# The convolution's output projection and the second down projection with weights as the moving operand, split in high and low parts, on eight Trainium2 cores

## The chip, the cores and the metric

The program runs on all 8 cores of one Trainium2 chip. The time is the device time of the slowest core in microseconds (us). Each core has a matrix engine (TensorE, PE in the rows; its weight loads PEld), a vector engine (VectorE, DVE), an engine for activation functions (ScalarE, ACT), GpSimd (POOL), and SyncE (SP), which issues the transfers. Matmul results land in PSUM, which has 8 banks of 512 fp32 per partition; all else lies in SBUF with its 128 partitions.

## What is computed

Two layers of a model in fp32, on 1024 tokens of 1024 channels. The first block mixes by two recurrences (RWKV and gated linear attention), then a gated feed-forward network and a gated embedding. The second block is the place of the change:

```python
def short_conv_mixer(h, w_in, w_conv, w_out):
    bcv = h @ w_in
    gate_b, gate_c, v = jnp.split(bcv, 3, axis=-1)
    u = gate_c * v
    conv = lax.conv_general_dilated(u, w_conv[:, None, :], ...)   # 3 taps along the tokens
    return (gate_b * conv) @ w_out                                # conv_out

def second_block(x, c, ...):
    ...
    h = modulate(rms_norm_2(x, norm_gains[i, 0]), sh_m, sc_m)
    h = short_conv_mixer(h, ...)
    x = x + g_m[:, None, :] * rms_norm_2(h, norm_gains[i, 1])
    h = modulate(rms_norm_2(x, norm_gains[i, 2]), sh_f, sc_f)
    h = (silu(h @ w_gate) * (h @ w_up)) @ w_down                  # ffn2, ffn2_down
    x = x + g_f[:, None, :] * rms_norm_2(h, norm_gains[i, 3])
```

`rms_norm_2` divides each token by the root of the mean of its squares over the 1024 channels and multiplies with a gain per channel. `w_out` is 1024 by 1024, `w_down` 2816 by 1024.

## The kernel before

Up to about 615 us every core works on the mixers. The last part, `back_end`, gives each core 128 tokens (and 2 before them for the convolution). Tiles there are channels by tokens: 128 channels on the partitions, up to 131 tokens along the free axis, so that `h`, the sum that runs through the layers, is 8 such tiles (`KD` = 8). Its stages follow one another: `mix_out`, `embed`, `ffn1`, `ffn1_down`, `gate`, `conv_in`, `conv_out`, `ffn2`, `ffn2_down`. `Steps` lists every product of the last part in this order, and the pieces of weights that they use, 128 by 1024 fp32 (512 KB) each. `Ring` holds 18 pieces in `raw`; SP loads piece n as soon as the last step that uses piece n - 18 is done.

In `product` (L2495) a step makes one output tile: 128 by 128 weights are the stationary operand, an activation tile of some 128 tokens is the moving one, both fp32, over 8 row tiles (22 in the down projections). A full fp32 product leaves two records in the trace. Steps take turns on 6 banks of PSUM (`bank`); `taken` names the semaphore that frees one.

After `conv_out` and `ffn2_down`, ACT `drain`s each output tile: its square, and the tile times its gain to `y`. POOL adds the squares (`add_outputs`), PE multiplies the sums with a matrix of ones (`sum_of_outputs`), which puts each token's sum on all partitions, ACT takes the root, and DVE (`stage_end`) inverts it, scales `y` and adds it to `h`, two tiles at a time. Then ACT scales `h` to `x` for `ffn2` (`take_stream`) or SP stores `h`.

In `conv_in`, DVE makes the three taps and the gated result `mixed_conv` tile by tile; in `ffn2` it makes `inner` from the gate and up products (`inputs`), with ACT's Silu between (`gates`).

An earlier part of the kernel, the input projections, already uses products with fp32r operands: `Weights` copies weights to fp32r (high, L222), subtracts (low, L230), and `products` (L243) sums high x high, high x low and low x high.

Of the kernel before, what the change touches and what calls it, by code (L numbers as in the profile page):

```python
# [19 lines left out]
P = 128  # L20
# [2285 lines left out]
class Steps:  # L2306
# [5 lines left out]
    def __init__(self, dram):  # L2312
        self.first, self.tiles, self.pieces, self.last_use, self.count = {}, [], [], [], 0
# [6 lines left out]
        self.swiglu("ffn1", dram["ffn_gate"], dram["ffn_up"], dram["ffn_down"])  # L2320
# [33 lines left out]
    def swiglu(self, stage, gate, up, down):  # L2354
        self.mark(stage, 0)
        for j in range(NF):
            self.tile(gate[j])
            self.tile(up[j])
        self.project(stage + "_down", down)
# [28 lines left out]
def back_end(core, dram, mixed, gains, out, ring):  # L2388
# [6 lines left out]
    with ExitStack() as ctx:  # L2395
        def sb(name, shape):
# [3 lines left out]
        mixed_conv, embed, inner = sb("mixed_conv", [P, KD, BLK]), sb("embed", [P, KD, TOK]), sb("inner", [P, NF, TOK])  # L2400
# [6 lines left out]
                 "gated_made", "u_taken", "u_made", "v_taken", "u_gated", "u_cut", "taps", "w_taken", "conv_made")  # L2407
        (made, embedded, gate_taken, gate_made, up_taken, inner_made, drained, squared, added, summed, rooted, recip, scaled,
         joined, ones_set, x_made, shift_set, ple_gate, gated_made, u_taken, u_made, v_taken, u_gated, u_cut, taps, w_taken,
         conv_made) = (core.sem(f"be_{n}") for n in names)  # L2410
# [6 lines left out]
        OF_STREAM = (FFN1, CONV, FFN2)  # L2417
        BEFORE = [(sum(PIECES if q in OF_STREAM else KD for q in range(r)), sum(3 if q in OF_STREAM else KD - 2 for q in range(r)))
                  for r in range(8)]
# [13 lines left out]
        def sums(r):  # L2433
            return ps[:, BANKS_OF_TILES + r % 2, 0:width(r)]

# [24 lines left out]
        def taken(n):  # L2460
# [3 lines left out]
            if stage in ("mix_out", "ffn1_down", "conv_out", "ffn2_down"):  # L2464
                return drained, KD * ("mix_out", "ffn1_down", "conv_out", "ffn2_down").index(stage) + i + 1
# [7 lines left out]
        def _(sp):  # L2473
            for n in range(R, len(steps.pieces)):
                sp.wait_ge(made, steps.last_use[n - R] + 1)
                ring.load(sp, n)
# [7 lines left out]
        def _(pe):  # L2484
            def product(n, x_of, columns=TOK, ready=None):

                if n >= BANKS_OF_TILES:
                    pe.wait_ge(*taken(n - BANKS_OF_TILES))
# [10 lines left out]
            def sum_of_outputs(r):  # L2499

                pe.wait_ge(*adds_by(r, KD - 2))
                if r >= 2:
                    pe.wait_ge(rooted, r - 1)
# [4 lines left out]
            def sum_of_stream(r):  # L2508

                pe.wait_ge(*adds_by(r, 3))  # L2510
                if r >= 2:
                    pe.wait_ge(rooted, r - 1)
# [13 lines left out]
            def down(stage, nth, r):  # L2526
                for m in range(KD):
                    product(steps.first[stage] + m, lambda k: inner[:, k, cols(r)], width(r),
                            (lambda k: (inner_made, nth * NF + k + 1)) if m == 0 else None)
                sum_of_outputs(r)  # L2530
# [8 lines left out]
            down("ffn1_down", 0, FFN1_OUT)  # L2539
# [5 lines left out]
            for m in range(KD):  # L2545
                product(steps.first["conv_out"] + m, lambda k: mixed_conv[:, k], BLK,
                        (lambda k: (conv_made, k + 1)) if m == 0 else None)
            sum_of_outputs(CONV_OUT)
            from_x("ffn2", 2 * NF, FFN2, with_shift(FFN2))
            down("ffn2_down", 1, FFN2_OUT)  # L2550

        @block.scalar
        def _(act):
            def take_root(r):
                act.wait_ge(summed, r + 1)
# [30 lines left out]

            def gates(nth, r):
                for j in range(NF):
                    act.wait_ge(gate_taken, nth * NF + j + 1)
                    if nth * NF + j >= 2:  # L2590
                        act.wait_ge(inner_made, nth * NF + j - 1)
                    bias = {} if r == FFN1 else {"bias": gate_in[:, j % 2, TOK:TOK + 1]}
                    act.activation(gate[:, j % 2, cols(r)], gate_in[:, j % 2, cols(r)], ACT.Silu, **bias).then_inc(gate_made, 1)  # L2593

# [22 lines left out]
            drain("conv_out", CONV_OUT)  # L2617
            take_stream(FFN2, CONV_OUT)
            gates(1, FFN2)
            drain("ffn2_down", FFN2_OUT)  # L2620

        @block.gpsimd
        def _(pool):
            pool.memset(root[:, CONV % 2, TOK:TOK + 1], 1.0).then_inc(ones_set, 1)

            def add_outputs(r):
                for m in range(1, KD - 1):
                    pool.wait_ge(*squares_by(r, m))
                    if m == 1:
                        if r >= 2:  # L2630
                            pool.wait_ge(summed, r - 1)
# [5 lines left out]
            def add_stream(r):  # L2637
                for i in range(1, PIECES):
                    pool.wait_ge(*squares_by(r, i))
                    if i == 1:  # L2640
                        if r >= 2:
                            pool.wait_ge(summed, r - 1)
# [17 lines left out]
            add_outputs(CONV_OUT)  # L2660
            add_stream(FFN2)
            add_outputs(FFN2_OUT)

        @block.vector
        def _(dve):
            def invert(r):
                dve.wait_ge(rooted, r + 1)
                dve.reciprocal(root[:, r % 2, cols(r)], root[:, r % 2, cols(r)]).then_inc(recip, 1)  # L2668

            def stage_end(r):  # L2670
# [4 lines left out]
                dve.wait_ge(recip, r + 1)  # L2675
# [7 lines left out]
                def join(i):  # L2683
# [5 lines left out]
                            2 * KD if r == PLE else KD * ((MIX, FFN1_OUT, CONV_OUT, FFN2_OUT).index(r) + 1))  # L2689
# [6 lines left out]
            def inputs(stage, nth, r):  # L2696
                invert(r)
                dve.wait_ge(recip, r + 1)
                columns = cols(r) if r == FFN1 else with_shift(r)
                size, rs = columns.stop - columns.start, root[:, r % 2, columns]  # L2700
                for j in range(NF):
                    n = steps.first[stage] + 2 * j
                    dve.wait_ge(made, n + 1)
                    if nth * NF + j >= 2:
                        dve.wait_ge(gate_made, nth * NF + j - 1)
                    dve.tensor_tensor(gate_in[:, j % 2, columns], bank(n, size), rs, ALU.mult).then_inc(gate_taken, 1)  # L2706
                    dve.wait_ge(made, n + 2)
                    dve.tensor_tensor(up_in[:, j % 2, columns], bank(n + 1, size), rs, ALU.mult).then_inc(up_taken, 1)  # L2708
                    dve.wait_ge(up_taken, nth * NF + j + 1)
                    dve.wait_ge(gate_made, nth * NF + j + 1)  # L2710
# [3 lines left out]
                    else:  # L2714
                        dve.scalar_tensor_tensor(inner[:, j, cols(r)], up_in[:, j % 2, cols(r)], up_in[:, j % 2, TOK:TOK + 1],
                                                 gate[:, j % 2, cols(r)], ALU.add, ALU.mult).then_inc(inner_made, 1)
# [17 lines left out]
            for m in range(KD):  # L2734
# [3 lines left out]
                dve.tensor_tensor(own_u, bank(n, TOK + 1), rs, ALU.mult).then_inc(u_taken, 1)  # L2738
                dve.wait_ge(u_taken, m + 1)
# [210 lines left out]
```

## Time and profile before

| | us |
|---|---|
| median of 3 runs (1004.62 to 1005.04) | 1004.65 |
| profiled execution | 1000.75 |
| its span, core 0, the slowest (others 984.4 to 998.7) | 999.0 |
| PE busy in the span | 860.5 |
| DVE, ACT, POOL busy | 543.1, 316.1, 190.7 |

The times of instructions come from the one profiled execution, whose own time stands beside its span: 1.75 us lie outside the span. Busy shares of the whole span mix stages with different limits, so the rows below are taken stage by stage.

### The profile page before, as it was taken

How to read it: one execution, taken by the hardware profiler on the slowest of the kernel's cores; microseconds unless marked ns; L12 is line 12 of the kernel's file. 1: busy time of each engine (PE TensorE's matmuls, PEld its weight loads, DVE VectorE, ACT ScalarE, POOL GpSimd, SP SyncE). 2: the span in 40 equal slices, each digit the busy share in tenths (PEclk: the TensorE clock that was granted, in tenths of full speed). 3: DMA queues.
4: the chain of work that ended last, by engine and by line, in shares of the span. 5: the costliest groups of instructions: out<-in, count | busy, mean ns of one | idle time of the engine just before them, and what ended most of it. 6: DMA issues, size and time to landing. Idle time of an engine off the chain costs nothing. (4 is left out here: it accounts for less than half of the span.)

```text
span 999.0 us, 26134 instructions; the slowest of 8 cores (984.4 to 999.0 us)
## 1 busy us (share of the span) xinstructions
PE 860.5 (86%) x11360; PEld 816.9 (82%) x11360; DVE 543.1 (54%) x1152; ACT 316.1 (32%) x758; POOL 190.7 (19%) x219
## 2 busy tenths in 40 slices
PE   3886967589999976599999997499999879899997
PEld 3786966479999953489888896499999879899997
DVE  4758676747999859346777675422210355222201
ACT  6326774641222336323333323140001220311111
POOL 3100001001122323644656610010000010100000
PEclk9987989889999978567999999799999899999999
DMA  9434310234544400100000002999879869789850
GB/s 259 147 95 138 109 61 1 73 119 164 217 152 161 171 24 0 38 4 3 5 4 5 4 5 75 322 325 298 284 236 302 274 203 292 254 253 297 278 185 22
DMA packets 43093, 146.29 MB, mean 146 GB/s; under 512 B 4770, under 2 KB 7586, under 8 KB 42980
## 3 DMA queue, kind: packets, MB, share of 16 engines
q1 hardware_dynamic: 42980, 144.63, 44.0%
q8 instruction: 90, 1.47, 0.6%
q14 instruction: 23, 0.19, 0.1%
HBM read 144.08 MB, written 0.52 MB: 145 GB/s over the span
## 5 line engine op out<-in xcount | busy, mean ns | idle before, releaser
L2495 PE MATMUL be_ps<-be_x,be_raw 128*128 128x130 f32 (+2 forms) x1792 | 206.1, 277 | 7.2 <-ACT be_x L2581 7.0
L2495 PEld LDWEIGHTS be_ps<-be_x,be_raw 128*128 128x128 f32 x1792 | 204.8, 193 | 8.3 <-issue 6.6
L243 PE MATMUL gp_acc<-xn_hi,wg_high 128*128 128x390 f32 (+1 forms) x216 | 56.1, 346 | 36.1 <-DVE gp_work L256 18.0
L2668 DVE RECIPROCAL be_root<-be_root 128x130 f32<-128x130 f32 (+1 forms) x8 | 7.7, 962 | 133.3 <-ACT be_root L2556 133.3
L2495 PE MATMUL be_ps<-be_inner,be_raw 128*128 128x130 f32 (+1 forms) x704 | 79.0, 275 | 0.0
L2495 PEld LDWEIGHTS be_ps<-be_inner,be_raw 128*128 128x128 f32 x704 | 78.9, 191 | 0.0
L243 PEld LDWEIGHTS gp_acc<-xn_hi,wg_high 128*128 128x128 f32 x216 | 41.0, 212 | 40.5 <-DVE gp_work L256 18.9
L1221 POOL TENSOR_TENSOR mixer<-rp_edge 128x256 f32<-128x256 f32 (+1 forms) x22 | 29.1, 1338 | 176.2 <-DVE rp_edge L256 176.2
L243 PE MATMUL rp_acc<-xn_hi,wr_high 128*128 128x390 f32 (+1 forms) x256 | 61.7, 333 | 0.6 <-DVE rp_edge L256 0.6
L243 PE MATMUL rp_acc<-xn_lo,wr_high 128*128 128x390 f32 (+1 forms) x256 | 60.6, 329 | 0.0
L243 PE MATMUL rp_acc<-xn_hi,wr_low 128*128 128x390 f32 (+1 forms) x256 | 59.9, 326 | 0.0
L2593 ACT ACTIVATE be_gate<-be_gate_in 128x130 f32<-128x130 f32 (+1 forms) x44 | 15.7, 357 | 129.1 <-DVE be_gate_in L2706 129.0
L2569 ACT ACTIVATE be_square<-be_ps 128x130 f32<-128x130 f32 (+1 forms) x32 | 8.9, 278 | 146.4 <-PE be_ps L2495 146.4
L243 PE MATMUL gp_acc<-xn_lo,wg_high 128*128 128x390 f32 (+1 forms) x216 | 53.6, 334 | 0.0
L243 PE MATMUL gp_acc<-xn_hi,wg_low 128*128 128x390 f32 (+1 forms) x216 | 53.5, 333 | 0.0
L1836 PE MATMUL rw_ps<-rw_mx,rw_xt 64*64 64x32 f32 x1280 | 48.4, 227 | 5.4 <-DVE rw_mx L2127 4.7
L1836 PEld LDWEIGHTS rw_ps<-rw_mx,rw_xt 64*64 64x64 f32 x1280 | 44.4, 144 | 9.3 <-DVE rw_mx L2127 6.8
L1098 DVE SCALAR_TENSOR_TENSOR ada_part<-ada,c,ada_part 128x256 f32<-128x256 f32 x119 | 51.1, 482 | 1.3
L2708 DVE TENSOR_TENSOR be_up_in<-be_ps,be_root 128x130 f32<-128x130 f32 (+1 forms) x44 | 12.9, 293 | 61.6 <-PE be_ps L2495 61.6
L243 PEld LDWEIGHTS rp_acc<-xn_hi,wr_high 128*128 128x128 f32 x256 | 45.6, 200 | 0.8 <-DVE rp_edge L256 0.7
L243 PEld LDWEIGHTS rp_acc<-xn_lo,wr_high 128*128 128x128 f32 x256 | 45.9, 202 | 0.0
L243 PEld LDWEIGHTS rp_acc<-xn_hi,wr_low 128*128 128x128 f32 x256 | 45.2, 199 | 0.0
(334 smaller groups left out, 1679.2 us busy)
## 6 DMA issues: line engine op xcount, KB each, us to landing
be_raw<-in_ffn_gate SPq DMA_DIRECT2D x44, 512.0 KB, 5.1
be_raw<-in_ffn_up SPq DMA_DIRECT2D x44, 512.0 KB, 5.3
ada<-in_ada SPq DMA_DIRECT2D x34, 512.0 KB, 5.5
be_raw<-in_ffn_down SPq DMA_DIRECT2D x32, 512.0 KB, 4.9
be_raw<-in_conv_in SPq DMA_DIRECT2D x24, 512.0 KB, 5.1
rows<-in_ada SPq DMA_DIRECT2D x14, 512.0 KB, 7.0
wr_raw<-in_w_rwkv SPq DMA_DIRECT2D x14, 512.0 KB, 6.1
wg_raw<-in_w_gla SPq DMA_DIRECT2D x13, 512.0 KB, 6.7
```

The costliest lines, as they stand in the source:

```text
L243: mm = pe.matmul(acc[:, s % 2, b, 0:(last - first) * HB], part[:, s % 2, k], x[:, k, first * HB:last * HB], start=(k == 0 and part is self ...
L1098: dve.scalar_tensor_tensor(part, weights, self.c[:, k:k + 1], part, ALU.mult, ALU.add).then_inc(self.step, 1)
L1221: ins = pool.tensor_tensor(out_of(s, first, last), x[:, first:last, 0:BLK], x[:, first:last, 2:HB], ALU.add)
L1836: return pe.matmul(out, lhs, moving, start=start, stop=True, skip_group_check=True)
L2495: mm = pe.matmul(bank(n, columns), raw[:, piece % R, at * P:(at + 1) * P], x_of(k), start=(k == 0), stop=(k == len(tiles) - 1))
L2569: act.activation(square[:, r % 2, m, cols(r)], bank(n, width(r)), ACT.Square).then_inc(squared, 1)
L2593: act.activation(gate[:, j % 2, cols(r)], gate_in[:, j % 2, cols(r)], ACT.Silu, **bias).then_inc(gate_made, 1)
L2668: dve.reciprocal(root[:, r % 2, cols(r)], root[:, r % 2, cols(r)]).then_inc(recip, 1)
L2708: dve.tensor_tensor(up_in[:, j % 2, columns], bank(n + 1, size), rs, ALU.mult).then_inc(up_taken, 1)
```

## The change

In `conv_out` and `ffn2_down` the operands change places. The activations (128 channels by 128 tokens) become stationary, the weights move: one row block of weights, 128 input channels by all 1024 output channels, is one piece, and goes through as two lots of 512 columns. The output then has tokens on the partitions and lies in two banks of PSUM (4 and 5) for the whole stage. Both operands are split into an fp32r copy (high) and the rest (low); high x high, high x low and low x high are summed. ACT copies, DVE subtracts; weights have four buffers each (`DEEP`), in SBUF that earlier parts no longer use. The sum of squares per token is taken by ACT's square with an accumulator, the root and its inverse are one column. A diagonal matrix of the inverse roots is the moving operand of 8 products that turn the rows back to channels by tokens and scale them in the same step; DVE joins them to `h` from PSUM, one tile at a time. A piece of these two stages is released by DVE's subtraction, not by PE.

```diff
-        self.project("conv_out", dram["conv_out"])
-        self.swiglu("ffn2", dram["ffn2_gate"], dram["ffn2_up"], dram["ffn2_down"])
+        self.rows("conv_out", dram["conv_out"])
+        self.swiglu("ffn2", dram["ffn2_gate"], dram["ffn2_up"])
+        self.rows("ffn2_down", dram["ffn2_down"])
...
+    def rows(self, stage, weights):
+
+        self.mark(stage, 0)
+        for k in range(weights.shape[2] // P):
+            self.add_pieces([weights[:, :, k * P:(k + 1) * P].rearrange("m p c -> p m c")], weights.shape[0])
+            self.split.append(len(self.pieces) - 1)
+            self.add([(len(self.pieces) - 1, 0)])
...
+            def by_rows_of(stage, before, x_high, x_low, ready):
...
+                for k in range(count):
+                    pe.wait_ge(low_ready, before + k + 1)
+                    pe.wait_ge(*ready(k))
+                    at = (before + k) % DEEP
+                    sums_of = [(x_high, high), (x_high, low), (x_low, high)]
+                    order = [(n, *pair) for n in range(2) for pair in sums_of] if k == count - 1 else [
+                        (n, *pair) for pair in sums_of for n in range(2)]
+                    for i, (n, x_part, w_part) in enumerate(order):
+                        mm = pe.matmul(ps[:, ROWS_AT + n], x_part[:, k, :], w_part[:, at, n * 512:(n + 1) * 512],
...
+            def turn_rows(r):
+
+                pe.wait_ge(diagonal_made, BY_TOKEN.index(r) + 1)
+                for m in range(KD):
+                    at = m % 2 * BLK
+                    ins = pe.matmul(ps[:, m // 2, at:at + BLK], by_rows[:, m // 4, m % 4 * BLK:(m % 4 + 1) * BLK], diagonal[:, :],
...
+            def split_high(q):
+
+                piece = steps.split[q]
+                act.wait_ge(loaded[piece % R], 16 * (piece // R + 1))
+                if DEEP <= q < KD:
+                    act.wait_ge(made, steps.first["conv_out"] + q - DEEP + 1)
+                elif q >= KD + DEEP:
+                    act.wait_ge(made, steps.first["ffn2_down"] + q - KD - DEEP + 1)
+                act.copy(high[:, q % DEEP], raw[:, piece % R]).then_inc(high_ready, 1)
...
+                for n in range(2):
+                    act.wait_ge(rows_made, before + n + 1)
+                    act.activation(square[:, 1, 4 * n:4 * n + 4, 0:BLK], ps[:, ROWS_AT + n].rearrange("p (a t) -> p a t", a=4), ACT.Square, accum_out=of_token[:, n:n + 1]).then_inc(rows_squared, 1)
...
+            def split_low(q):
+                dve.wait_ge(high_ready, q + 1)
+                dve.tensor_tensor(low[:, q % DEEP], raw[:, steps.split[q] % R], high[:, q % DEEP].bitcast(F32), ALU.subtract
+                                  ).then_inc(low_ready, 1)
...
+                dve.tensor_scalar(diagonal[:, :], cst(core, "ident"), of_token[:, 3:4], None, ALU.mult).then_inc(diagonal_made, 1)
+                for m in range(KD):
+                    if m % 2 == 0:
+                        dve.wait_ge(turned, PIECES * (before // 2) + m // 2 + 1)
+                    at = m % 2 * BLK
+                    ins = dve.scalar_tensor_tensor(h[:, m, own], ps[:, m // 2, at:at + BLK], post_gain[r](m), h[:, m, own],
+                                                   ALU.mult, ALU.add)
...
-            stage_end(CONV_OUT)
+                if m >= KD - 3:
+                    split_low(m - KD + 3)
+            for q in (KD - 2, KD - 1):
+                whole_to_low(q)
+            for q in range(3, KD):
+                split_low(q)
+            rows_end(CONV_OUT)
```

On PE, from the end of `conv_in` to the first products of `ffn2`, there stood before (`be_raw` is the ring, `be_part` and `be_square` the squares):

```order
L2495 MATMUL be_ps<-be_x,be_raw 128x131 x176
L2495 MATMUL be_ps<-be_mixed_conv,be_raw 128x128 x64
L2504 MATMUL be_ps<-be_part,const 128x128
L2506 MATMUL be_ps<-be_square,const 128x128
L2495 MATMUL be_ps<-be_x,be_raw 128x129 x16
```

and now, with the last of 8 row blocks shown for one half of the columns (`be_high` and `be_low` are the split weights, `be_conv_high` and `be_conv_low` the split activations):

```order
L2567 MATMUL be_ps<-be_high,be_conv_high 128x512
L2567 MATMUL be_ps<-be_low,be_conv_high 128x512
L2567 MATMUL be_ps<-be_high,be_conv_low 128x512
L2580 MATMUL be_ps<-be_diagonal,be_by_rows 128x128 x8
L2524 MATMUL be_ps<-be_x,be_raw 128x129 x16
```

64 products of 128 columns have become 48 of 512, and 8 products with the diagonal stand where the two with ones stood.

On DVE, from the last gate work of `ffn2` to the end of the program, there stood before:

```order
L2715 SCALAR_TENSOR_TENSOR be_inner<-be_up_in,be_gate 128x128
L2668 RECIPROCAL be_root<-be_root 128x128
L2681 TENSOR_TENSOR be_y<-be_y,be_root 128x2x128 x2
L2686 TENSOR_TENSOR be_h<-be_h,be_y 128x2x128
L2681 TENSOR_TENSOR be_y<-be_y,be_root 128x2x128
L2686 TENSOR_TENSOR be_h<-be_h,be_y 128x2x128
```

and now, from the split of the third row block of `ffn2_down`:

```order
L2803 TENSOR_TENSOR be_low<-be_raw,be_high 128x1024
L2809 TENSOR_TENSOR be_inner_low<-be_whole,be_inner_high 128x128 x2
L2803 TENSOR_TENSOR be_low<-be_raw,be_high 128x1024 x19
L2815 COPY be_by_rows<-be_ps 128x512
L2817 TENSOR_TENSOR be_of_token<-be_of_token 128x1
L2818 COPY be_by_rows<-be_ps 128x512
L2820 RECIPROCAL be_of_token<-be_of_token 128x1
L2823 TENSOR_SCALAR be_diagonal<-const,be_of_token 128x128
L2828 SCALAR_TENSOR_TENSOR be_h<-be_ps,gains,be_h 128x128 x8
```

DVE, which had nothing in `ffn2_down` before its reciprocal, now has 19 subtractions of 1024 columns there, and its work behind the last product starts with two copies out of PSUM.

## Rows read from the trace of the kernel before

**Rows 1.** The page: busy share of engines in tenths, 40 slices of the span.
```profile
PE   3886967589999976599999997499999879899997
DMA  9434310234544400100000002999879869789850
```

**Rows 2.** The chain that ended last: start us, us, engine, tile and line.
```profile
813.02 53.91 PE be_ps L2495 x480
...
867.29 0.50 PE be_ps L2506 x2
...
870.34 0.41 ACT be_x L2581
...
870.88 5.73 PE be_ps L2495 x32
...
877.06 114.36 PE be_ps L2495 x1024
...
996.13 0.33 DVEq L2395
```

**Rows 3.** Windows of `conv_in`, `conv_out`, `ffn2`, `ffn2_down`: us, busy per engine, granted clock, DMA.
```profile
812.58:852.47 39.89, 39.89 (x357) 39.89 (x357) 23.91 (x78) 0.37 (x1) 0.00 (x0) 1.00 0.90 285
852.47:866.93 14.46, 14.46 (x132) 14.46 (x130) 0.97 (x4) 3.83 (x15) 2.88 (x7) 1.00 0.90 295
877.06:952.00 74.94, 74.94 (x673) 74.94 (x673) 20.76 (x65) 10.49 (x24) 0.00 (x0) 1.00 0.88 281
952.00:991.42 39.42, 39.42 (x355) 39.42 (x354) 0.65 (x2) 5.23 (x16) 2.61 (x6) 1.00 0.28 97
```

**Rows 4.** PE in time, products of L243: start us, us of the group.
```profile
323.58 0.72 PE L243 MATMUL rp_acc<-xn_hi,wr_high 128*128 128x390 f32 x3
324.15 0.64 PE L243 MATMUL rp_acc<-xn_lo,wr_high 128*128 128x390 f32 x3
...
334.67 0.64 PE L243 MATMUL rp_acc<-xn_hi,wr_low 128*128 128x390 f32 x3
```

**Rows 5.** Lines by operation: duration in ns, least, median and most.
```profile
L222 ACT CAST wr_high<-wr_raw x28: 599/616/627, 191.4 to 356.0; 128x512 fp32r<-128x512 f32 x28
L1200 ACT ACTIVATE mixer<-mixer x1: 1062/1062/1062, 268.5 to 268.5; 128x1024 f32<-128x1024 f32 x1
L483 DVE TENSOR_TENSOR gp_work<-gp_work x8: 424/1224/1226, 78.7 to 155.7; 128x1024 f32<-128x1024 f32 x6, 128x256 f32<-128x256 f32 x2
```

**Rows 6.** Lines by operation, shapes near those at a stage's end.
```profile
L416 ACT ACTIVATE by_token<-gp_side,const x2: 682/684/687, 42.3 to 42.9; 128x512 f32<-128x512 f32 x2
L665 DVE COPY mixer<-gs_ps_state x1: 692/692/692, 177.4 to 177.4; 128x512 f32<-128x512 f32 x1
L529 DVE RECIPROCAL by_token<-by_token x1: 195/195/195, 52.1 to 52.1; 128x16 f32<-128x16 f32 x1
L2751 DVE TENSOR_SCALAR be_conv<-be_u,vec x8: 286/286/286, 816.0 to 851.9; 128x128 f32<-128x128 f32 x8
L992 DVE SCALAR_TENSOR_TENSOR mixer<-mixer,gm_decay,gm_ps_k x8: 341/342/349, 192.1 to 208.2; 128x128 f32<-128x128 f32 x8
```

**Rows 7.** DMA packets in 640 to 650, 634 to 638, 994.8 to 999 us.
```profile
q1 hardware_dynamic: 926, 3.37, 99.4%
...
DMA packets 986, 1.21 MB, mean 303 GB/s; under 512 B 35, under 2 KB 909, under 8 KB 986
q1 hardware_dynamic: 986, 1.21, 98.9%
...
DMA packets 1088, 0.52 MB, mean 125 GB/s; under 512 B 64, under 2 KB 1088, under 8 KB 1088
q1 hardware_dynamic: 1088, 0.52, 43.2%
```

**Rows 8.** SP in time, issues of `ffn2_down`; the page, KB and median us to landing.
```profile
921.76 41.48 SPq L2378 DMA_DIRECT2D be_raw<-in_ffn_down  x24
...
be_raw<-in_ffn_down SPq DMA_DIRECT2D x32, 512.0 KB, 4.9
```

More of the change, by code:

```diff
@@ L2312, in __init__ @@
     def __init__(self, dram):
-        self.first, self.tiles, self.pieces, self.last_use, self.count = {}, [], [], [], 0
+        self.first, self.tiles, self.pieces, self.last_use, self.split, self.count = {}, [], [], [], [], 0
         self.project("mix_out", dram["w_out"])
@@ L2463, in taken @@
             i = n - steps.first[stage]
[L2464 to L2465 removed]
+            if stage in ("mix_out", "ffn1_down"):
+                return drained, KD * ("mix_out", "ffn1_down").index(stage) + i + 1
+            assert stage not in ("conv_out", "ffn2_down")
             if stage in ("ffn1", "ffn2"):
@@ L2474, in _ @@
             for n in range(R, len(steps.pieces)):
-                sp.wait_ge(made, steps.last_use[n - R] + 1)
+                if n - R in steps.split:
+                    sp.wait_ge(low_ready, steps.split.index(n - R) + 1)
+                else:
+                    sp.wait_ge(made, steps.last_use[n - R] + 1)
                 ring.load(sp, n)
@@ L2485, in product @@
             def product(n, x_of, columns=TOK, ready=None):
-                if n >= BANKS_OF_TILES:
+                if BANKS_OF_TILES <= n and not steps.first["ffn2"] <= n < steps.first["ffn2"] + BANKS_OF_TILES:
                     pe.wait_ge(*taken(n - BANKS_OF_TILES))
@@ L2538, in _ @@
             from_x("ffn1", 2 * NF, FFN1, every)
-            down("ffn1_down", 0, FFN1_OUT)
+            for m in range(KD):
+                product(steps.first["ffn1_down"] + m, lambda k: inner[:, k], TOK, (lambda k: (inner_made, k + 1)) if m == 0 else None)
+            sum_of_outputs(FFN1_OUT)
             for m in range(KD):
@@ L2544, in _ @@
             from_x("conv_in", 3 * KD, CONV, with_shift(CONV))
[L2545 to L2548, printed above, removed]
-            from_x("ffn2", 2 * NF, FFN2, with_shift(FFN2))
-            down("ffn2_down", 1, FFN2_OUT)
+            for n in range(BANKS_OF_TILES):
+                if (steps.first["conv_out"] - 1 - n) % BANKS_OF_TILES in (ROWS_AT, ROWS_AT + 1):
+                    pe.wait_ge(*taken(steps.first["conv_out"] - 1 - n))
+            by_rows_of("conv_out", 0, conv_high, conv_low, lambda k: (whole_low, k + 1))
+            for n in range(BANKS_OF_TILES):
+                pe.wait_ge(*taken(steps.first["conv_out"] - 1 - n))
+            turn_rows(CONV_OUT)
+            pe.sem_inc(made, 1)
+            from_x("ffn2", 2 * NF, FFN2, with_shift(FFN2))
+            for n in range(BANKS_OF_TILES):
+                if (steps.first["ffn2_down"] - 1 - n) % BANKS_OF_TILES in (ROWS_AT, ROWS_AT + 1):
+                    pe.wait_ge(*taken(steps.first["ffn2_down"] - 1 - n))
+            by_rows_of("ffn2_down", KD, inner_high, inner_low, lambda k: (whole_low, KD + k + 1))
+            for n in range(BANKS_OF_TILES):
+                pe.wait_ge(*taken(steps.first["ffn2_down"] - 1 - n))
+            turn_rows(FFN2_OUT)
         @block.scalar
@@ L2616, in _ @@
             take_stream(CONV, PLE)
-            drain("conv_out", CONV_OUT)
+            for q in range(KD):
+                if q >= KD - 3:
+                    split_high(q - KD + 3)
+                whole_to_high(q)
+            for q in range(3, KD):
+                split_high(q)
+            rows_end(CONV_OUT)
             take_stream(FFN2, CONV_OUT)
             gates(1, FFN2)
-            drain("ffn2_down", FFN2_OUT)
+            whole_to_high(KD + NF - 1)
+            for q in range(KD + 3, KD + NF):
+                split_high(q)
+            rows_end(FFN2_OUT)
         @block.gpsimd
```

145 lines of the change are left out of this document (107 added, 38 removed).

## Prediction

> **What bounds the kernel now.** I read the page first, then the chain that ended last, then each stage of the last part by itself. The page [rows 1] shows TensorE (PE) busy in nine tenths or more of nearly every slice of the last third, and the DMA engines busy in seven tenths or more of most of them until near the end. The reader is to see that two things could bind here, the matmuls or the loading of weights. The chain [rows 2] decides between them: from 813.02 to 866.93 us and from 877.06 to 991.42 us it is matmuls of one line, L2495, with no wait for a load in between. So each microsecond of matmul time taken from these stages is a microsecond of the kernel, until something else ends later. Between the stages stand two pieces that are no matmuls: 3.95 us from the last product of `conv_out` (866.93) to the first of `ffn2` (870.88), and 4.7 us from the last product of `ffn2_down` (991.42) to the last join (996.13).
>
> The windows [rows 3] give the two stages that the change touches. `conv_out` takes 14.46 us and `ffn2_down` 39.42 us, PE is busy throughout at a granted clock of 1.00, VectorE (DVE) does 0.97 and 0.65 us in them, ScalarE (ACT) 3.83 and 5.23 us. In terms of 128 input channels by all 1024 output channels (I call this a row block: 8 of them in `conv_out`, 22 in `ffn2_down`) that is 1.81 and 1.79 us each.
>
> **What the change costs and saves, step by step.**
>
> *Matmuls.* A row block was 8 products with full fp32 operands; it becomes 6 products with fp32r operands and 512 moving columns. The trace has no fp32r product of 512 columns. The nearest are those of L243, in threes of 390, 390 and 260 columns, each with its own weight load: from 324.15 to 334.67 us 22 such threes start [rows 4], 0.478 us each for 1040 columns, 0.46 ns a column. 512 columns then take 235 ns and a row block 1.41 us. From both sides: the supply below cannot go faster than DVE's 1.22 us a row block, so 1.25 us is the floor whatever PE can do; and the first three after work of another kind took 0.57 us (323.58 to 324.15), by which a row block that always began anew would take 1.68 us. I take 1.41, because it is the mean over a long run of products of the same kind. Thirty row blocks then take 42.3 us, with 0.2 us each for the end of the last product 42.7, against 14.46 + 39.42 = 53.9. **Saved: 11.2 us.**
>
> The Trainium skill ("TensorE: Matmul & The Clock Gate", section "Back-to-back issue gap") gives an isolated gap of N/2.4 + 2.5 ns, 216 ns for 512 columns; by it a row block would take 1.29 us and the 30 would save 14.9 us. For a three it gives 0.441 us where the row has 0.478, so I stay with the row.
>
> *The splits.* Each row block of weights (128 by 1024) is now copied to fp32r by ACT (high part) and subtracted by DVE (low part). ACT took 616 ns for a copy of 512 columns and 1062 ns for another function of 1024, DVE 1224 ns for two operands of 1024 [rows 5]. I use 1.06 and 1.22. Both are under 1.41, so neither sets the pace. The loop through the four buffers closes too: PE frees a buffer, ACT refills its high part (1.06), DVE its low part (1.22), PE uses it (1.41), with some 0.15 us of handing on 3.9 us, against 4 x 1.41 = 5.6 us. At the start: row blocks 0, 1 and 2 are split in the last three steps of the stage before, where DVE was busy 23.91 of 39.89 us (`conv_in`) and 20.76 of 74.94 us (`ffn2`) [rows 3]; 1.22 us more in a step of 5.4 or 3.6 us fits, and so do the copy and the subtraction of each activation tile. After PE's last product of that stage DVE still has the last gate work (some 0.7 us), the split of block 2, two small subtractions (0.3 each) and the split of block 3: block 3 is ready 0.7 + 1.2 + 0.6 + 1.2 = 3.8 us on, PE wants it at 3 x 1.41 = 4.2. After that DVE gains 0.2 us per block. Cost: nothing, and if DVE needed 1.41 us or more it would be the pace.
>
> *The end of each stage.* Sums of squares by GpSimd and two products with ones, root, reciprocal over 128 columns and the scaling are replaced. Counted from the last product, at T: the second ACT square over 512 columns from PSUM, priced as another function of that shape, 0.68 [rows 6]; DVE adds two columns, 0.15 (16 columns of a reciprocal took 0.20); DVE's second copy of 512 columns, 0.69, hides ACT's root of one column; reciprocal 0.2; the diagonal, a scaled identity of 128 columns, 0.29; two fp32 products, 0.72 (one alone took 0.50 until it landed [rows 2], the next adds 39.42 / 176 = 0.22); two joins of 128 columns from PSUM, 0.34 each. With 0.03 us for each handing on and 0.14 us into PE (estimates from the gaps between pieces of the chain) the first pair of tiles is joined at T + 3.7. Before `ffn2` ACT's first scaled tile (0.41 [rows 2]) and 0.14 us follow: PE starts at T + 4.25, before it was 3.95. That ACT's read of the accumulator costs nothing is a guess; if it costs as much as such a short operation (0.2), each end is 0.2 longer. The 16 products after that (5.73 us [rows 2]) wait for the scaled tiles and stay as they are: the joins come every 0.7 us, ACT's work on a pair takes longer. At the very end the eight joins follow one another, 0.7 us per pair, and the last is done at T + 5.75, before it was T + 4.7. **Lost: 0.3 + 1.05 us.**
>
> *Loading.* Same bytes, but each row block is gathered from 8 places, 512 bytes per run in place of 4 KB. From the DMA rows [rows 7]: 3.37 MB in packets of 4 KB used 99.4% of 16 engines for 10 us, 193 ns a packet; where most packets had 1 KB (874, with 77 of 4 KB) they took 55 ns; the 1024 packets of 512 bytes that store the output 28 ns. The line through the first two gives 32 ns for 512 bytes. A row block has 1024 of them: 1.8 to 2.1 us on 16 engines, against 1.55 before. The ring holds 18 pieces, and the first of `ffn2_down` is issued at 921.76 us [rows 8], 30.2 us before the stage begins [rows 3]. With 5 us from issue to landing, as such loads have now [rows 8], block k lands at -25.2 + 2.07 k us in the stage; the last (k = 21) at 18 us, and ACT wants it at 21 x 1.41 - 1.06 - 1.22 = 27.3 us. So the load is hidden as long as a piece takes less than 2.5 us. `conv_out` has more room still: its pieces are due from 822 on, and the first is split at about 842.
>
> *Sum:* 11.2 - 1.35 = 9.85 us less. The profiled execution took 1000.75 us (span 999.0), and would take 990.9. The three timed runs have their median at 1004.65, 3.9 us above it, for work that this change does not touch. **Forecast: 1004.65 - 9.85 = 994.8 us.**
>
> **The rivals.**
>
> *DVE sets the pace.* If an fp32r product of 512 columns takes 216 ns or less, a row block takes the 1.25 to 1.29 us that the splits allow: 30 x 0.12 to 0.16 us more saved, 990 to 991.2 us. For it: a three holds three weight loads and three operands of unequal length, here two products of equal length use one stationary tile in turn. Against: no row of L243 goes under 0.46 ns a column. Chance 0.13.
>
> *Splits late.* Should DVE need 1.5 us for a split and its wait, row blocks take 1.55 us, the gain is 30 x 0.24 - 1.35 = 5.9 us, 998.8 us. For it: one chain over three engines with a margin of 0.2 us per block. Against: DVE's rows of 1024 columns have their median and their longest within 2 ns [rows 5]. Chance 0.08.
>
> *Short runs (slower).* If a gathered piece takes over 2.5 us, PE waits for the last blocks of `ffn2_down`; each further 0.1 us costs 21 x 0.1 = 2.1 us, at 3.0 us (47 ns a packet) the gain is gone, and at 3.3 us the time is 1012 us. For it: no load in this trace gathers runs of 512 bytes from places far apart while all eight cores load. Against: the 1 KB loads kept 303 GB/s, 3.0 us would be 175 GB/s. Chance 0.07.
>
> The Trainium skill speaks for this rival ("DMA: Bandwidth & Descriptors", section "Latency and other measured facts"): copies whose rows lie 512 KiB apart reached 207 GB/s per direction. The eight runs of a `conv_out` block lie 512 KiB apart, those of `ffn2_down` 1408 KiB; by 207 GB/s a piece takes 2.53 us, an estimate that lies on the edge named above.
>
> *No gain to speak of.* The two ends grow by 3 to 5 us each (accumulator, handing on across five engines), 1001 to 1005 us; or every row block takes the 1.68 us named above, 1002.8 us. The prices are all from rows of like size, so 0.05. The forecast itself: 0.67.
>
> **How the numbers follow.** 0.2%, 2 us, is about what a measurement of this kernel can tell from no change. Forecast, first and second rival are all faster (0.88); of the third about 0.05 is slower, the rest and the fourth are spread over the bound. Faster 0.87, same 0.06, slower 0.07. Range: down to the first rival, 990.2; up past the second, 999.4. The forecast's own range, with 1.38 to 1.44 us a row block and ends of up to 0.4 us more, is 993.5 to 996.
>
> **What the profile will show.** Right: products of 512 columns about 235 ns apart, 1.41 us per row block, no wait of PE inside either stage; `conv_out` about 11.4 us, `ffn2_down` 31.2; 4.25 us from the last row product of `conv_out` to the first product of `ffn2`; 5.75 us from the last row product to the last join; packets of 512 bytes at 28 to 33 ns. Wrong: PE waiting for `low` inside the stages (splits), ACT waiting for a load (short runs), products at 215 ns (first rival), or a granted clock under 1.00 while they run.

## The result, and the profile after

The changed kernel takes 989.87 us (median of 4 runs, 989.09 to 991.75) against 1004.63 us (4 runs on the same chip): ratio 0.9861, 95% interval 0.9843 to 0.988, 12.1 to 15.8 us less. A later measurement gave 0.9868 (0.9834 to 0.9902). The profiled execution took 991.75 us, its span on the slowest core, 6, is 990.0 us. Some executions show a lower granted clock on one half of the chip or both and take 20 to 80 us longer; every time and ratio in this document leaves them out (2 of 11 executions of the kernel before and 3 of 7 of the last version below, on the same chip).

The program's time depends on when its slowest core begins the last part. That differs by 7 to 25 us between the cores of one profile, and the code up to there is the same in both kernels. So I compare stages, core by core: from the first product of `conv_out` to the end, the kernel before takes 146.4 to 147.0 us by core and the changed kernel 133.1 to 133.5. **13.2 to 13.9 us are the change's**; 9.85 were forecast.

The page's slices, PE, granted clock and DMA (before: [rows 1]):

```profile
PE   4886967579999977399999998499999879999997
...
PEclk9987989879999979576989999699999989999999
DMA  8434310224545510100000000798878958978992
```

The chain that ended last, core 6 (before: [rows 2]):

```profile
857.12 10.24 PE be_ps L2567 x45
867.38 0.70 ACT be_square L2674 x2
868.10 0.69 DVE be_by_rows L2815
868.94 0.60 DVE be_by_rows L2818
869.65 0.30 DVE be_diagonal L2823
870.08 0.70 PE be_ps L2580 x4
870.80 0.62 DVE be_h L2828 x2
...
877.28 75.04 PE be_ps L2524 x672
952.32 29.30 PE be_ps L2567 x129
...
984.34 2.75 PE be_ps L2580 x16
987.12 0.35 DVE be_h L2828
```

The path is still matmuls, then a chain over three engines at each end; no load is in it. Windows of core 6: `conv_in`, `conv_out`, idle, turning products, first 16 products of `ffn2`, `ffn2_down`, idle, turning products (before: [rows 3]; the columns are the same, clock behind the five engines):

```profile
811.76:856.87 45.11, 45.11 (x388) 45.11 (x389) 27.65 (x90) 8.54 (x22) 2.20 (x3) 0.97 0.83 242
856.88:868.02 11.14, 11.14 (x51) 8.90 (x49) 8.26 (x12) 5.99 (x9) 0.28 (x1) 1.00 1.00 366
868.02:870.08 2.06, 0.00 (x1) 0.03 (x1) 1.80 (x5) 1.02 (x4) 0.00 (x0) 1.00 1.03 416
870.08:872.10 2.02, 2.02 (x17) 1.97 (x18) 1.30 (x5) 0.66 (x3) 0.00 (x0) 1.00 1.01 402
871.99:876.83 4.84, 4.62 (x36) 4.24 (x35) 0.97 (x4) 3.13 (x11) 2.19 (x3) 1.00 0.13 50
952.07:982.28 30.21, 30.21 (x135) 24.68 (x133) 25.02 (x24) 22.47 (x25) 0.00 (x0) 1.00 0.67 166
982.28:984.34 2.06, 0.00 (x1) 0.03 (x1) 1.80 (x5) 1.02 (x4) 0.00 (x0) 1.00 0.00 0
984.34:987.08 2.74, 2.74 (x16) 2.45 (x16) 1.74 (x6) 0.00 (x0) 0.00 (x0) 0.70 0.14 39
```

`conv_out` takes 11.15 us for 14.46 and `ffn2_down` 30.21 for 39.42: PE is never idle in them, a row block takes 1.367 us in the mean (1.47 the first, 1.36 each from the third on). Behind each stage PE stands idle for 2.06 us. Then the same eight turning products take 2.02 us at a clock of 1.00, but 2.74 at 0.70. On core 1 it is the other end that is slow, and more so:

```profile
853.97:856.03 2.06, 0.00 (x1) 0.03 (x1) 1.80 (x5) 1.02 (x4) 0.00 (x0) 1.00 0.94 314
856.03:859.54 3.51, 3.51 (x17) 3.51 (x18) 1.83 (x6) 1.72 (x6) 0.00 (x0) 0.54 0.98 330
859.34:863.33 3.99, 3.99 (x35) 3.99 (x35) 0.61 (x3) 2.27 (x8) 2.18 (x3) 0.95 0.55 139
970.85:972.87 2.02, 2.02 (x16) 1.83 (x16) 1.30 (x5) 0.00 (x0) 0.00 (x0) 1.00 0.04 8
```

From the last row product to `ffn2`'s first, cores 0, 6 and 7 take 3.97 us, cores 4 and 5 4.75, cores 1 to 3 5.36 (before 3.96 on all). `ffn2`, from its first product to the first row product of `ffn2_down`, takes 80.08, 79.8 and 79.23 us on them (before 81.03 to 81.54).

The splits (before, the nearest shapes: [rows 5]) and the loads of the row blocks (before: [rows 7, 8]), by line with shapes, then the transfers in 930 to 940 us and in 920 to 975 us:

```profile
L2803 DVE TENSOR_TENSOR be_low<-be_raw,be_high 128x1024 fp32r<-128x1024 f32 x30 | 36.0, 1222 | 1.8
L2660 ACT CAST be_high<-be_raw 128x1024 fp32r<-128x1024 f32 x30 | 31.1, 1048 | 5.3 <-PE be_ps L2567 5.2
q1 hardware_dynamic: 4679, 2.36, 89.5%
be_raw<-in_ffn_down SPq DMA_DIRECT2D x22, 512.0 KB, 7.5
```

ACT idles for PE to free a buffer, never for a load: the supply runs ahead. A packet of 512 bytes takes 0.895 x 160 us / 4679 = 30.6 ns of one DMA engine, a row block 1.96 us of all 16; the 22 row blocks of `ffn2_down` land 2.03 us apart in the mean. The last of them lands 18.8 us into the stage, ACT takes it at 24.8 us.

### The profile page after: what moved, and what is told of

It is laid out like the page before. It is cut to its first block and busy times, and to the rows that moved or that the text cites. A ratio compares the mean times of both kernels' runs of the same rounds, so it can differ in the third digit from the quotient of the medians.

```text
span 990.0 us, 25695 instructions; the slowest of 8 cores (973.8 to 990.0 us)
## 1 busy us (share of the span) xinstructions
PE 854.7 (86%) x11084; PEld 802.2 (81%) x11084; DVE 583.3 (59%) x1220; ACT 346.8 (35%) x794; POOL 185.6 (19%) x207
## 5 line engine op out<-in xcount | busy, mean ns | idle before, releaser
L243 PE MATMUL gp_acc<-xn_hi,wg_high 128*128 128x390 f32 (+1 forms) x216 | 56.3, 347 | 34.7 <-DVE gp_work L256 17.0
L243 PEld LDWEIGHTS gp_acc<-xn_hi,wg_high 128*128 128x128 f32 x216 | 41.0, 212 | 39.0 <-DVE gp_work L256 18.0
L243 PE MATMUL rp_acc<-xn_hi,wr_high 128*128 128x390 f32 (+1 forms) x256 | 62.4, 336 | 0.7 <-DVE rp_edge L256 0.7
L243 PE MATMUL rp_acc<-xn_lo,wr_high 128*128 128x390 f32 (+1 forms) x256 | 60.5, 329 | 0.0
L243 PE MATMUL rp_acc<-xn_hi,wr_low 128*128 128x390 f32 (+1 forms) x256 | 60.2, 327 | 0.0
L243 PE MATMUL gp_acc<-xn_lo,wg_high 128*128 128x390 f32 (+1 forms) x216 | 53.9, 335 | 0.0
L243 PE MATMUL gp_acc<-xn_hi,wg_low 128*128 128x390 f32 (+1 forms) x216 | 53.0, 330 | 0.0
L243 PEld LDWEIGHTS rp_acc<-xn_hi,wr_high 128*128 128x128 f32 x256 | 46.3, 202 | 1.2 <-DVE rp_edge L256 0.8
L2847 DVE TENSOR_TENSOR be_up_in<-be_ps,be_root 128x130 f32<-128x130 f32 (+1 forms) x44 | 12.9, 293 | 57.6 <-PE be_ps L2524 57.6
L243 PEld LDWEIGHTS rp_acc<-xn_lo,wr_high 128*128 128x128 f32 x256 | 45.8, 202 | 0.0
L243 PEld LDWEIGHTS rp_acc<-xn_hi,wr_low 128*128 128x128 f32 x256 | 45.5, 200 | 0.0
L243 PEld LDWEIGHTS gp_acc<-xn_lo,wg_high 128*128 128x128 f32 x216 | 40.9, 211 | 0.0
L243 PEld LDWEIGHTS gp_acc<-xn_hi,wg_low 128*128 128x128 f32 x216 | 40.2, 207 | 0.0
L2524 PE MATMUL be_ps<-be_inner,be_raw 128*128 128x130 f32 x352 | 39.6, 274 | 0.0
```

Source lines behind the costliest of these rows:

```text
L243: mm = pe.matmul(acc[:, s % 2, b, 0:(last - first) * HB], part[:, s % 2, k], x[:, k, first * HB:last * HB], start=(k == 0 and part is self ...
L2524: mm = pe.matmul(bank(n, columns), raw[:, piece % R, at * P:(at + 1) * P], x_of(k), start=(k == 0), stop=(k == len(tiles) - 1))
```

## The experiments

**One part alone.** `conv_out` changed, `ffn2_down` as before:

```diff
-        self.rows("ffn2_down", dram["ffn2_down"])
+        self.project("ffn2_down", dram["ffn2_down"])
...
-            rows_end(FFN2_OUT)
+            stage_end(FFN2_OUT)
```

> Only conv_out in the new form; ffn2_down, its drains and its end as before. First theory (terms of the forecast): 14.46 us become 11.5 and the gap behind grows by 0.3, so 2.7 us less than before, and ffn2 takes its 81 us. Second theory (a reading of the changed kernel's trace: conv_out 11.15 us, and the first products of ffn2 faster because the granted clock does not fall as far there): 14.45 to 11.15, gap and ffn2 together 0.4 to 1.0 us less, so 3.7 to 4.3 us less in all, on every core. If the ffn2 part belongs to the last stage (its splits, its pieces), ffn2 is back at 81 us here.

Core 0, `conv_out`, `ffn2`, `ffn2_down`:

```profile
848.22:859.37 11.15, 11.15 (x51) 8.91 (x49) 8.27 (x12) 5.99 (x9) 0.28 (x1) 1.00 0.98 318
863.34:943.50 80.16, 79.94 (x709) 79.56 (x709) 21.71 (x69) 13.63 (x35) 2.19 (x3) 1.00 0.83 273
943.50:982.97 39.47, 39.47 (x356) 39.47 (x354) 0.65 (x2) 5.25 (x16) 2.61 (x6) 1.00 0.30 98
```

From `conv_out` to the end 142.2 to 142.8 us by core: 3.6 to 4.3 us less than the 146.4 to 146.5 that six of the eight cores took before. The second theory holds: what `ffn2` gained comes from the end of `conv_out`. The program's ratio, 0.9927 (0.99 to 0.9953), is 4.7 to 10 us less, more than either theory says; the time at which the slowest core begins the last part is in it, so it cannot tell 2.7 from 4.

**What a product costs.** Each product of 512 columns as two of 256:

```diff
-                        mm = pe.matmul(ps[:, ROWS_AT + n], x_part[:, k, :], w_part[:, at, n * 512:(n + 1) * 512],
+                        for half in range(2):
+                            to = slice(half * 256, half * 256 + 256)
+                            mm = pe.matmul(ps[:, ROWS_AT + n, to], x_part[:, k, :], w_part[:, at, n * 512 + half * 256:n * 512 + half * 256 + 256],
```

> Each product of 512 columns as two of 256. If a product costs its columns alone (0.445 ns each), a row block stays at 1.367 us and ffn2_down at 30.2 us. If it costs 0.417 ns a column and 15 ns more for being a product (which gives 228 ns for 512), 12 products take 1.46 us, ffn2_down 32.2 us, conv_out 11.9. If each product waits for its own weight load (188 ns in the trace), a row block takes 2.26 us and ffn2_down 49.6.

```profile
851.93:863.68 11.75, 11.75 (x99) 11.55 (x97) 8.27 (x12) 6.02 (x9) 0.27 (x1) 1.00 0.99 331
947.73:979.65 31.92, 31.92 (x267) 31.72 (x265) 25.11 (x24) 22.55 (x25) 0.00 (x0) 1.00 0.59 152
```

48 more products cost 0.60 us, 132 more 1.71: 12.5 to 13 ns each. So a product costs 12.9 ns and 0.420 ns a column (228 - 12.9 over 512). As a test, the same two numbers give the threes of L243 as 3 x 12.9 + 1040 x 0.420 = 476 ns, where the row has 478 [rows 4]. The weight loads, recorded as 188 to 192 ns each, overlap one another: they too start 120 ns apart, and no product waits for one.

**What sets the pace.** One of the three sums of products left out:

```diff
-                    sums_of = [(x_high, high), (x_high, low), (x_low, high)]
+                    sums_of = [(x_high, high), (x_high, low)]
```

> Left out: the product of the low part of the activations with the high part of the weights, so 4 products per row block, 0.91 us of PE. If PE sets the 1.367 us now, the pace falls until DVE's split sets it: 1.222 us and a handing on of 0.03 to 0.1 us, 1.25 to 1.32 us a block, ffn2_down 26 to 27.5 us, conv_out about 10. If the splits set it already (rival: 1.367 is DVE's pace with its waits), ffn2_down stays at 30 us. If neither (loads), it stops on a load and ACT is seen to wait for it.

Core 0, the two stages, and who waited for DVE's split:

```profile
853.09:862.75 9.66, 9.04 (x35) 5.43 (x33) 8.26 (x12) 5.58 (x8) 0.27 (x1) 1.00 1.00 328
947.40:972.73 25.33, 24.94 (x91) 14.86 (x89) 23.76 (x24) 22.02 (x24) 0.00 (x0) 1.00 0.75 189
...
  PEld be_ps L2567: 10.9, 26
```

PE sets the pace in the changed kernel; without its third part DVE does. DVE's splits then start 1.135 us apart though each is recorded as 1.22, since one begins before the other's record ends. So the margin of the changed kernel is 0.23 us per row block, not the 0.15 of the records. The floor is 25.3 us, below my bounds of 26 to 27.5.

**The buffers.** `DEEP = 2`, then `DEEP = 3`:

> Two buffers in place of four for the high and the low weights. By the forecast's loop (PE frees a buffer, ACT refills, DVE refills, PE uses it: 3.9 us by its prices, 3.8 by the prices measured since: 1.05, 1.22, 1.37 and 0.15 for handing on), a row block then takes 1.9 to 1.95 us, ffn2_down 40 to 43 us, conv_out 13.5 to 15, and the gain of the change is gone. Rival: the splits are far enough ahead for two buffers; then 30.2 and 11.15 us stay. The loop that this measures, divided by 4, says how far four buffers are from binding.

> Three buffers. Two buffers gave 2.0 us per row block, a loop of 4.0 us; by that three give 1.34 us, just under PE's 1.367, and ffn2_down stays at 30.2 to 30.5 us, conv_out at 11.15 to 11.3. If the loop is not shared out evenly (DVE, which also splits the activations, comes late at the start of a stage), each stage loses up to 1 us there and keeps its pace behind it.

Two buffers, core 2, both stages:

```profile
848.05:863.51 15.46, 12.48 (x51) 8.44 (x49) 8.71 (x12) 7.24 (x10) 0.28 (x1) 1.00 1.01 329
947.57:991.80 44.23, 34.66 (x135) 23.11 (x133) 25.47 (x24) 23.27 (x25) 0.00 (x0) 1.00 0.42 109
```

Three buffers, core 1, `conv_out` with 0.4 us of idle PE, and what PE's longer waits in both stages were for (us, times):

```profile
855.99:867.25 11.26, 10.87 (x48) 8.33 (x46) 8.67 (x12) 6.69 (x10) 0.19 (x1) 1.00 1.01 341
...
  DVE be_low L2803: 0.6, 4
```

With two, pairs of row blocks follow one another every 4.1 us, 2.05 us a block, and the gain is gone (1001.5 us in a single run). With three, `ffn2_down` takes 30.56 to 30.63 us and `conv_out` 11.26 to 11.30: 0.5 us lost, a little more than the first theory allowed. It is not lost at the start, as the other theory had it: the first four row blocks follow one another as with four buffers, those behind them 1.36 to 1.41 us apart. The loop is 4.1 us (forecast 3.9), so four buffers have room for 1.03 us a block where PE needs 1.36, and three, at 1.37, fall just short.

**Loading.** The two matrices lie in memory as row blocks, 4 KB per partition in one run:

```diff
-            self.add_pieces([weights[:, :, k * P:(k + 1) * P].rearrange("m p c -> p m c")], weights.shape[0])
+            self.add_pieces([weights[k].rearrange("p (m c) -> p m c", m=KD)], KD)
```

> The two weight matrices lie in memory as row blocks, 4 KB per partition in one run, in place of 8 runs of 512 bytes. If loading is hidden, as forecast, conv_out stays at 11.15 and ffn2_down at 30.2 us, with 193 ns packets in place of 31 ns ones. If the short runs cost something elsewhere (they take DMA engines from the pieces of ffn2 or from the start of the stages), ffn2 or the stages become shorter by 0.3 us or more.

Core 6, packets and time to landing in 880 to 920 us, and `conv_out`:

```profile
DMA packets 3222, 11.79 MB, mean 295 GB/s; under 512 B 354, under 2 KB 354, under 8 KB 3219
...
be_raw<-in_ffn_down SPq DMA_DIRECT2D x9, 512.0 KB, 4.6
837.70:848.85 11.15, 11.15 (x57) 9.49 (x57) 9.46 (x16) 5.35 (x7) 0.27 (x1) 1.00 0.97 338
```

Pieces of `ffn2_down` land after 4.6 us (5.0 those issued behind them) in place of 7.5, and no stage changes by more than 0.03 us. The short runs cost time, all of it hidden. (This one run took 997.0 us: its slowest core began the last part at 649.5 us, that of the changed kernel's profile at 644.2.)

**The diagonal.** The rows scaled by DVE behind the root, turned with the identity:

```diff
-                dve.tensor_scalar(diagonal[:, :], cst(core, "ident"), of_token[:, 3:4], None, ALU.mult).then_inc(diagonal_made, 1)
+                for n in range(2):
+                    dve.tensor_scalar(by_rows[:, n], ps[:, ROWS_AT + n], of_token[:, 3:4], None, ALU.mult).then_inc(diagonal_made, 1)
```

> DVE scales the rows by the inverse root as it copies them out of PSUM, and PE turns them with the identity; no diagonal, no copies ahead of the root. First theory: the copies of the shipped kernel lie partly under ACT's squares and root, so here one scaled copy (0.69 us) comes behind the root where the diagonal (0.29) stood, and the copy that stood between sum and inverse is gone: PE starts to turn at T + 2.3 us in place of T + 2.06, each end 0.25 us longer. Rival: the diagonal is worth a whole copy, 0.7 us per end. Second rival: nothing or a gain, since the chain loses one copy.

Core 5: idle and turning products, at the end of `conv_out` and of `ffn2_down`:

```profile
863.92:866.29 2.37, 0.00 (x1) 0.02 (x1) 1.21 (x4) 1.02 (x4) 0.00 (x0) 1.00 1.03 418
866.29:868.31 2.02, 2.01 (x17) 1.97 (x18) 1.81 (x6) 0.64 (x3) 0.00 (x0) 1.00 1.00 404
978.52:980.89 2.37, 0.00 (x1) 0.02 (x1) 1.21 (x4) 1.02 (x4) 0.00 (x0) 1.00 0.00 0
980.89:984.20 3.31, 3.30 (x16) 3.16 (x16) 2.36 (x7) 0.00 (x0) 0.00 (x0) 0.55 0.13 40
```

The diagonal is worth 0.31 us an end (2.37 for 2.06), near the 0.25 of the first theory. What the theory missed: at the program's end all eight cores now show a lower clock (three of eight did in the changed kernel's profile), with 3.08 to 3.45 us for the turning products, so that `conv_out` to the end takes 134.3 to 135.0 us, 1.1 to 1.8 more than the changed kernel's.

**The clock.** Products that nothing reads while PE would be idle, in the changed kernel, and in the kernel before:

```diff
             def turn_rows(r):
 
+                kept = conv_high if r == CONV_OUT else inner_high
+                for i in range(8):
+                    pe.matmul(ps[:, 7], kept[:, 0, :], high[:, (len(steps.split) - 1 if r == FFN2_OUT else KD - 1) % DEEP, 0:512], start=True, stop=True)
```

> Ahead of the eight products with the diagonal, 8 products of 512 columns (1.82 us) whose result nothing reads, while PE would sit idle for 2.06 us. First theory: the granted clock falls because PE sits idle there. Then it stays at 1.00 on all cores at both ends, the eight products take 2.02 us everywhere (now 3.51 us at one end or 2.74 at the other, by core), the gap behind conv_out is 3.97 us on all cores, and the program is 0.3 to 0.6 us shorter. Rival: the clock falls for what went before, the idle time has no part in it; then the same cores show the same slow eight products, and the time is within 0.2 us.

```diff
             sum_of_outputs(CONV_OUT)
+            for i in range(12):
+                pe.matmul(ps[:, 6, 0:BLK], cst(core, "ones"), mixed_conv[:, 0], start=True, stop=True)
```

> The kernel before, with 12 products with ones that nothing reads behind the sum of conv_out, where PE sits idle for 3.1 us. If the 1.0 us that ffn2 gained came from the granted clock (0.50 to 0.73 in its first products before, 1.00 in the changed kernel), ffn2 goes from 81.0 to 81.5 us to 80.1 us here with nothing of the change made, and the gap stays at 3.96. If it came from the new joins (tiles handed on earlier or closer together), ffn2 stays at 81.0 or above.

In the changed kernel, core 1, end of `conv_out`: the filler, then the turning products:

```profile
862.90:865.05 2.15, 2.00 (x9) 1.31 (x7) 1.80 (x5) 1.20 (x5) 0.00 (x0) 1.00 0.97 343
865.05:867.10 2.05, 2.05 (x17) 2.00 (x18) 1.30 (x5) 0.65 (x3) 0.00 (x0) 1.00 1.02 416
```

All eight cores are alike now: the turning products take 2.05 us at both ends, `ffn2` 80.08 us. From `conv_out` to the end 132.6 to 132.8 us, 0.3 to 0.9 less. (The time, 0.9837 of before, 0.9788 to 0.9886, is too wide to show it.) In the kernel before, the first 16 products of `ffn2` without and with the filler, from start to end:

```profile
870.88:876.61 5.73, 5.73 (x34) 5.55 (x35) 1.10 (x4) 3.21 (x11) 2.18 (x3) 0.70 0.18 49
```

```profile
877.56:882.49 4.93, 4.71 (x34) 4.25 (x35) 1.09 (x4) 3.21 (x11) 2.19 (x3) 1.00 0.16 21
```

With the end of `conv_out` untouched (the gap stays 3.96 us), `ffn2` falls from 81.03 to 81.54 us to 80.25 on all cores. So PE's idle time lowers the clock (to 0.70 in the mean here), and 0.8 to 1.3 us of `ffn2` hang on it. (The program took 1006.6 us in this one run, no less than before: its slowest core began the last part at 646.9 us, that of the profile before at 638.5.)

**What the first products of `ffn2` wait for.** The filler, and all of ACT's scaled tiles ahead of its squares:

```diff
-                    if i:
+                    if i and r != FFN2:
                         squares(i - 1)
-                squares(PIECES - 1)
+                for i in range(PIECES if r == FFN2 else 1):
+                    squares(i if r == FFN2 else PIECES - 1)
...
-                    if i == 1:
+                    if i == (3 if r == FFN2 else 1):
                         sum_of_stream(r)
```

> The changed kernel with the filler of the earlier run, and ACT makes all eight scaled tiles for ffn2 before the squares (the sum behind the fourth tile of output instead of the second). If the first 16 products of ffn2 wait for ACT's tiles, which stand behind squares now, they take about 3.9 us in place of 4.84, and ffn2 79.2 us in place of 80.08. Rival: the joins on DVE set the pace (0.62 us per pair), then 0.3 us less at most; or the later sum makes PE wait for a bank, then as much is lost as won.

PE on core 1, with the filler alone, and with both:

```profile
866.99 4.84 PE L2524 MATMUL be_ps<-be_x,be_raw 128*128 128x129 f32 x32
```

```profile
871.53 7.80 PE L2524 MATMUL be_ps<-be_x,be_raw 128*128 128x129 f32 x64
```

64 records now follow one another without a wait. The first 32 end 4.23 us after they start, where the filler alone has 4.84 and 3.9 was expected; `ffn2` takes 79.47 us, 0.61 less. So the tiles were late because of the squares; a third of the expected gain did not come. The time is 0.9848 of before (0.9822 to 0.9874).

**A faster version.** Both remedies at every place of the last part that has such an idle time or such squares (fillers also behind the sums of `ffn1_down` and of the gated embedding, tiles first also in `ffn1` and `conv_in`), beside the changed kernel again:

> The changed kernel, with what the runs so far point to: the products that keep PE busy ahead of the turning products at both ends, and likewise behind the sums of ffn1_down and of the gated embedding (11 and 17 products with the identity that nothing reads), and all scaled tiles ahead of the squares in the three stages that begin with them. From the stages: 1.2 us by the two kinds that ran already, 1.7 to 2.5 us where the gate products now run at 0.5 to 0.9 of the clock, 0.6 to 2 in the first products of conv_in, 0.6 each for the two further reorderings: 4.5 to 6.5 us less than the changed kernel. If the clock there falls for another reason than PE's idle time, 2.4 us.

> The changed kernel as it is, for the comparison with the run before it on the same chip: 0.986 of the kernel before, the interval of its first measurement being 0.9843 to 0.988, and 13.2 to 13.4 us less on each core from conv_out to the end.

Core 1 of each, the changed kernel first, behind the sum of `ffn1_down`: idle time and the products of `gate`, without and with 11 filling products:

```profile
789.29 16.61 PE L2524 MATMUL be_ps<-be_h,be_raw 128*128 128x130 f32 x128 [2.69 <-DVE be_h L2791]
```

```profile
780.88 2.62 PE L2530 MATMUL be_ps<-const 128*128 128x128 f32 x22
783.74 14.96 PE L2524 MATMUL be_ps<-be_h,be_raw 128*128 128x130 f32 x128 [0.24 <-DVE be_h L2801]
```

`gate` takes 14.96 us on all cores, where the changed kernel has 14.96 to 17.55. The whole last part takes 341.4 to 342.9 us against 345.3 to 349.6, 5.3 us less in the mean of the cores (4.5 to 6.5 expected). The program takes 982.8 us (median, 981.9 to 984.72), 0.9802 of before (0.9774 to 0.983), beside 990.56 us (984.99 to 993.2), 0.9868 (0.9834 to 0.9902), for the changed kernel. Neither the runs nor the intervals overlap. What each place gave is shown for `gate` alone; the others were changed together.

## Why the prediction was right, and where its sizes were off

*What bounds.* Right: PE's products are the path, and their time came off the end. Of the 3.4 to 4.0 us by which the stages beat the forecast, 1.4 are the matmul term and the rest are the ends and `ffn2`.

*Matmuls.* The step "512 columns then take 235 ns and a row block 1.41 us" was mis-sized: 228 ns and 1.367 us, so that the two stages save 12.56 us for 11.2. I had charged a row of unequal products by the column; the 256-column run shows a part per product besides, and fewer, longer products carry less of it. The Trainium skill ("TensorE: Matmul & The Clock Gate", "Back-to-back issue gap") puts 2.5 ns on a product beside its columns, where the runs show 12.9: its 216 ns for 512 columns are 12 too low, my 235 were 7 too high, and the measurement decides.

*Splits and buffers.* "Cost: nothing" is right, the loop near its forecast. The records of DVE and ACT overstate a back-to-back split (1.22 against 1.135, 1.05 against 0.95), so the first rival's floor lies at 1.135 and not at 1.25 us a block. The measured time is that rival's, 990 us, but not by its mechanism: a product takes 228 ns and not 216, and PE, at 1.367 us a block, stays above either floor.

*The ends.* At a full clock the first pair is joined at T + 3.4 (forecast 3.7) and PE starts at T + 3.97 (4.25). The accumulator, whose cost of nothing was called a guess, costs 0.19 us, the 0.2 of the alternative; but the square ahead of it passes on after 0.49 us, so that both together take the 0.68 forecast for the square alone, which is luck. Copies and small operations that begin before the record of the one ahead ends, and joins that start every 0.26 us (0.34 forecast), make the rest shorter. "Before it was T + 4.7" was misread as well: 996.13 us is where the last join but one ends (the two are recorded from 995.71 us on, for 0.75 us), and the last ends at T + 5.05. So "Lost: 0.3 + 1.05 us" is too much. Where the clock stays up, the last join ends at T + 4.94 (5.75 forecast) and the program 7.3 to 7.5 us after the last product, before 7.5 to 7.6. Where the clock falls, these are T + 5.5 and 7.7 to 7.8, and the first end loses 0.8 to 1.4 us, of which `ffn2` gives back 0.3 to 0.85, as PE waits less for ACT's tiles there. The clock at the ends I had not weighed at all.

*"The 16 products after that ... stay as they are"* is the step that failed. They took 5.7 us on six cores and 6.2 on two because PE had been idle for 3.1 us and the clock had fallen, not only because of ACT's tiles. The turning products shorten that idle time, and the 16 take 4.84 us or less; the run of the kernel before with filling products shows nearly the same gain (4.93 us) with nothing of the change made.

*Loading.* Right: 30.6 ns a packet (28 to 32 forecast), and hidden: the last piece landed 18.8 us into `ffn2_down` (18 forecast), 6.0 us before ACT wanted it (9 forecast). For the third rival the Trainium skill's 207 GB/s ("DMA: Bandwidth & Descriptors", "Latency and other measured facts") would make a piece 2.53 us, an estimate; here the pieces land 2.03 us apart, and the measurement decides.

*Sum.* 12.56 from the stages and 0.6 to 1.3 net from the ends and `ffn2`, 13.2 to 13.9 in all, where 11.2 - 1.35 = 9.85 stood. The median, 989.87 us, lies 4.9 below the forecast and 0.3 below the lower end of the range, 990.2 (the first rival's own sum gives 990.0). The stages alone would give 1004.65 - 13.2 to 13.9 = 990.8 to 991.5 us, inside the range; the last microsecond comes, as far as these profiles tell, from when the slowest core began the last part, and the range's lower end held nothing for that.

## What to carry to other kernels

Price a matmul with a part per product and a part per column, fitted from rows of two sizes, before a change that makes products longer. Price an instruction that repeats back to back by the distance of the starts, not by its record. Where PE waits for a chain over other engines, look at the granted clock of the products behind the wait: filling the wait with products that nothing reads gave back up to 2.6 us a place here.

## What was not expected of the hardware

After the same 2.06 us without a product, the clock of the next eight products falls at one end and holds at the other, on every core of the three profiles of this code (the changed kernel twice, the contiguous weights once). Where `conv_in` had taken 45.0 to 45.1 us, the end of `conv_out` kept its 2.02 us and the last end took 2.74 to 2.85; where `conv_in` had taken 46.0 or 46.6, the turning products behind `conv_out` took 3.5 or 2.9 us and those of the last end 2.02. That pattern is not fixed: in the run with products of 256 columns, with the same 2.06 us, four cores kept the full clock at both ends, three lost it at both (3.4 to 3.6 us), and one at the last alone. So the idle time alone does not decide it, and what else does these runs don't settle. That it is part of the cause is shown by the fillers: where they leave PE 0.16 us idle, all products at both ends run at the full clock on all cores.
